# Position code added to the residual by accumulating DMAs instead of storing x with its positions

**Profiler page.** One profiled execution on the slowest core, in us unless ns is written; L12 is line 12 of the kernel. 1 busy time (PEld: TensorE's weight loads), 2 busy tenths in 40 slices (PEclk: granted clock), 3 DMA queues, 4 the chain that ended last, 5 costly groups with the idle time before them and its releaser, 6 DMA issues.

```text
span 2944.0 us, 44047 instructions; the slowest of 8 cores (2921.4 to 2944.0 us)
## 1 busy us (share of the span) xinstructions
PE 2690.0 (91%) x14892; PEld 1303.8 (44%) x14892; DVE 1721.3 (58%) x2704; ACT 775.1 (26%) x1483; POOL 458.3 (16%) x405
## 2 busy tenths in 40 slices
PE   1555999998678999999999999999999999999997
PEld 1355444444334554444444444444344444444443
DVE  6856478999486775154455455446545545545546
ACT  1367234555354554300100100103310010010013
POOL 1110033233342222000000000001400000000004
PEclk9997999999799999999999999999999999999999
DMA  9998879897637335455655644455974554554555
GB/s 223 172 281 217 172 159 198 182 181 158 175 67 189 141 142 143 72 90 97 101 86 91 109 73 87 79 101 107 254 132 72 82 77 72 81 78 72 80 78 172
DMA packets 185687, 378.47 MB, mean 129 GB/s; under 512 B 20656, under 2 KB 60400, under 8 KB 173568
## 3 DMA queue, kind: packets, MB, share of 16 engines
q0 software_dynamic: 105200, 207.63, 44.7%
q1 hardware_dynamic: 80272, 168.02, 17.9%
HBM read 508.18 MB, written 75.04 MB: 198 GB/s over the span
## 4 chain that ended last, share of the span: by engine, by line
PE 79%; DMA 10%; DVE 5%; issue 3%; ACT 1%; POOL 1%; SPq 0%; DVEq 0%; ACTq 0%; POOLq 0%
PE PS L1839 29%; PE PS L1864 28%; PE PS L1768 7%; DMA SB<-w_ada 5%; PE PS L1058 3%; PE PS L1069 3%; PE PS L1077 2%; PE PS L1883 2%; DMA rec<-SB 2%; DVE SB L863 1%; DMA SB<-ymix 1%; PE PS L1785 1%; PE PS L1125 1%; DMA SB<-w_out 1%; PE PS L469 1%
## 5 line engine op out<-in xcount | busy, mean ns | idle before, releaser
L1839 PE MATMUL PS<-SB 128*128 128x512 bf16 x4096 | 889.5, 379 | 0.0
L1864 PE MATMUL PS<-SB 128*128 128x512 bf16 x3840 | 837.2, 380 | 8.7 <-ACT SB L1962 6.9
L2098 DVE TENSOR_TENSOR SB<-PS,SB 128x512 f32<-128x512 f32 x928 | 636.0, 691 | 153.6 <-DVE SB L2098 111.5
L2084 DVE TENSOR_TENSOR SB<-SB 128x512 bf16<-128x512 f32 x256 | 181.1, 708 | 755.3 <-ACT SB L1998 755.3
L1839 PEld LDWEIGHTS PS<-SB 128*128 128x128 bf16 x4096 | 400.5, 98 | 480.9 <-issue 0.3
L1864 PEld LDWEIGHTS PS<-SB 128*128 128x128 bf16 x3840 | 375.8, 98 | 465.1 <-issue 14.4
L1998 ACT ACTIVATE SB<-PS 128x512 f32<-128x512 f32 x256 | 152.9, 598 | 1221.1 <-PE PS L1839 1221.1
L1628 POOL DMA_DIRECT2D SB<-w_ff x128 | 95.1, 743 | 1465.2 <-PE PS L1864 733.4
L1768 PE MATMUL PS<-SB 128*128 128x512 bf16 x1024 | 225.2, 381 | 8.9 <-DMA SB<-w_out 8.9
L1768 PEld LDWEIGHTS PS<-SB 128*128 128x128 bf16 x1024 | 100.3, 98 | 128.7 <-issue 12.6
L469 PE MATMUL PS<-SB 128*128 128x2 bf16 x1280 | 44.3, 164 | 82.0 <-DMA SB<-w_ada 81.8
(11 more groups left out here) (201 smaller groups left out, 2296.0 us busy)
## 6 DMA issues: line engine op xcount, KB each, us to landing
SB<-w_ff POOLq DMA_DIRECT2D x128, 1024.0 KB, 9.5
SB<-w_ada POOLq DMA_DIRECT2D x80, 512.0 KB, 11.3
SB<-xp SPq DMA_DIRECT2D x16, 1024.0 KB, 6.5
ys<-SB SPq DMA_DIRECT2D x16, 1024.0 KB, 5.5
yp<-SB SPq DMA_DIRECT2D x15, 1024.0 KB, 4.1
SB<-rec SPq DMA_DIRECT2D x32, 386.0 KB, 6.2
rec<-SB SPq DMA_DIRECT2D x16, 516.0 KB, 16.4
SB<-xs SPq DMA_DIRECT2D x8, 1024.0 KB, 43.0
```

The costliest lines, as they stand in the source:

```text
L1839: mm = e.matmul(PS[(G * 8 + i) % 4][:, :], lhsT=wv[:, k, (cc % 2) * 128:(cc % 2 + 1) * 128], rhs=HTU[u][k][:, th * 512:(th + 1) * 512], st ...
L1864: mm = e.matmul(PS[4 + n % 4][:, :], lhsT=AT[G % 2][:, cc, t * 128:(t + 1) * 128], rhs=wv[:, cc, (nb % 2) * 512:(nb % 2 + 1) * 512], start ...
L2084: done.inc(e.tensor_tensor(out=AT[G % 2][:, cc, th * 512:(th + 1) * 512], in0=R, in1=R, op=ALU.mult), ("sq", G, i))
L2098: done.inc(e.tensor_tensor(out=fsl, in0=PS[bank][:, :], in1=fsl, op=ALU.add), ("f", G, n))
```

**Old kernel.**

| | before |
|---|---|
| time, median of 3 | 2948.45 us (2948.05 to 2951.51) |
| profiled execution, its own time | 2945.56 us |
| span of the profiled core | 2944.0 us (cores 2921.4 to 2944.0) |
| TensorE busy | 2690.0 us, 91% |
| VectorE busy | 1721.3 us, 58% |
| ScalarE busy | 775.1 us, 26% |
| GpSimd busy | 458.3 us, 16% |
| chain that ended last | PE 79%, DMA 10%, DVE 5%, issue 3% |

**Task.**

```python
x = x_sample + grid_pos_embed(x_sample.shape[1])   # latent unit only; the prompt unit has none
# position code: columns 0:1024 depend on the grid row (t // 64), columns 1024:2048 on the grid column (t % 64)
h = rmsnorm(x, g_pre_mix) * (1.0 + scale_m) + shift_m
u_a, v_a, u_b = split(h @ w_in)
y_a = chunk_mlp_mixer(u_a, v_a, ...)
y_b = s5_mixer(u_b, ...)
mix = concat([rmsnorm(y_a), rmsnorm(y_b)]) @ w_out
x = x + gate_m * rmsnorm(mix, g_post_mix)           # the output stage adds here
h = rmsnorm(x, g_pre_ffn) * (1.0 + scale_f) + shift_f
x = x + gate_f * rmsnorm(square(relu(h @ w_ff1)) @ w_ff2, g_post_ffn)
```

**Change tried.** The store of unit 0's x with its positions is gone, with the wait for it ahead of unit 1's loads. In its place the column table POSC (128 x 1024) and the row table (16 x 1024, each row written 8 times) are stored once, 512 KB each, early in the start stage. The output stage loads plain x for unit 0 and GpSimd issues two accumulating DMAs per tile, 512 KB each, which add the tables to the tile in SBUF; it waits for them before its addition.

```diff
--- before.py
+++ after.py
@@ -85,7 +85,8 @@
     y_out = [dout("ys", [1024, 2048]), dout("yp", [1024, 2048])]
     ns_out = dout("ns", [128, 512])
 
-    xpos_d = scratch("xpos", [1024, 2048])
+    posc_d = scratch("posc", [128, 1024])
+    posr_d = scratch("posr", [128, 1024])
     rec1_d = scratch("rec1", [32, 128, 772])
     rec2_d = scratch("rec2", [32, 128, 864], BF16)
     ub_d = scratch("ub", [8, 128, 2048], BF16)
@@ -374,17 +375,15 @@
         for i in range(8):
             xload(e, i)
         dv, ac, pe_ = C("s_dve"), C("s_act"), C("s_pe")
+        e.wait_ge(ac.sem, ac["row"])
+        ps = C("st_pos", 16)
+        ps.inc(e.dma_start(out=posc_d, in_=POSC))
+        ps.inc(e.dma_start(out=posr_d.rearrange("(r m) x -> r m x", m=8), in_=ROWT.unsqueeze(1).to_broadcast([16, 8, 1024])), "all")
         for gt in range(8):
             e.wait_ge(ac.sem, ac["bt", gt, 1])
             C("st_bt%d" % (gt % 2), 16).inc(
                 e.dma_start(out=rec1_d[4 * gt:4 * gt + 4, :, 0:256].rearrange("g p w -> p g w"),
                             in_=BTS[gt % 2].bitcast(F32).rearrange("p (g w) -> p g w", g=4)), gt)
-        xp = C("st_xpos", 16)
-
-        def keep_x(t0, t1):
-            for gt in range(t0, t1):
-                e.wait_ge(dv.sem, dv["pos", gt])
-                xp.inc(e.dma_start(out=xpos_d[gt * 128:(gt + 1) * 128, :], in_=XS[gt]), gt)
 
         def tables(c):
             e.wait_ge(ac.sem, ac["cos", c])
@@ -392,10 +391,7 @@
                                                            in_=TAB[c % NTAB].rearrange("p (a g) w n -> p a (g w n)", a=2)), c)
 
         for c in range(8):
-            if c < 4:
-                keep_x(2 * c, 2 * c + 2)
             tables(c)
-        e.wait_ge(xp.sem, xp[7])
         e.wait_ge(pe_.sem, pe_["T", 0])
         for i in range(8, 12):
             xload(e, i)
@@ -708,6 +704,9 @@
         u, h = divmod(q, 2)
         for k in ks:
             e.wait_ge(pe_.sem, pe_["t", q, k])
+            if q == 0 and k == 0:
+                ps = C("st_pos", 16)
+                e.wait_ge(ps.sem, ps["all"])
             if q in (0, 2) and k == 0:
                 for n in range(2 if q == 0 else NTAB):
                     c = C("st_bt%d" % n if q == 0 else "st_tab%d" % ((11 + n) % NTAB), 16)
@@ -1646,7 +1645,7 @@
             if i >= 2:
                 e.wait_ge(sty.sem, sty["res", i - 2])
                 e.wait_ge(ac.sem, ac["xn", i - 2])
-            ld.inc(e.dma_start(out=XT[i % 2][:, :], in_=xrows(xpos_d if u == 0 else x_in[1], t)), ("res", i))
+            ld.inc(e.dma_start(out=XT[i % 2][:, :], in_=xrows(x_in[u], t)), ("res", i))
             if i == 0:
                 e.wait_ge(ga.sem, ga["mt", 1, 7])
                 for n in range(2):
@@ -1729,6 +1728,12 @@
         for i in range(16):
             ld = C("ld_x_%d" % (i % 2), 16)
             e.wait_ge(ld.sem, ld["res", i])
+            if i < 8:
+                pp = C("ld_pos_%d" % (i % 2), 16)
+                pp.inc(e.dma_start(out=XT[i % 2][:, 1024:2048], in_=posc_d, accum_op=ALU.add))
+                pp.inc(e.dma_start(out=XT[i % 2][:, 0:1024], in_=posr_d[16 * i:16 * i + 16, :].unsqueeze(0)
+                                   .to_broadcast([8, 16, 1024]), accum_op=ALU.add), i)
+                e.wait_ge(pp.sem, pp[i])
             e.wait_ge(dv.sem, dv["mg", i])
             done.inc(e.tensor_tensor(out=XT[i % 2][:, :], in0=XT[i % 2][:, :], in1=MIX[i % 3], op=ALU.add), ("x1", i))
         behind = {("ff2", 16, 0): (0, 1), ("ff2", 16, 1): (2, 3), ("ff1", 18, 0): (4,), ("ff1", 18, 1): (5, 6, 7)}
```

**Estimate beforehand.** Transfers were taken to bound the start stage and TensorE to pace the output stage and the rest. 2948.5 - 10 (start) + 5 (seven tiles) + 11 (first tile) = about 2955 us, range 2935 to 2990 us.

**Outcome.** Run time went up by 1.4%.

The kernel became slower: 2989.84 us (median of 6 runs, 2983.81 to 3010.26) against 2950.47 us before, a ratio of 1.014 with a 95% interval of 1.0106 to 1.0174. The profiled execution took 3010.26 us, the longest of the six. On two of its cores TensorE was granted a clock of 0.81 for some 160 us after the output stage, so it is read here by stage and not by its end. Most kernels here had some executions in which the cores of one die ran slower by some per cent; the medians include them (leaving them out moves none by more than 1.4 us), and the ratios do not.

A forecast was written before the change was run, and what follows sets the result against it.

The forecast's parts named there:

- The slow case: Output stage: an accumulating DMA at half the rate of a load costs some 7 us in each tile, 2990 us or more.
- The start stage: Start stage, where transfers are the busy party: with 8 MB of stores gone it ends 10 us earlier.
- 14 us back from the table stores: Start stage: about 14 of the 18.1 us that ScalarE waits for table stores come back on the path.
- 4 us lost to the early stores of the tables: Start stage: two new 512 KB stores among the w_ada loads that pace TensorE cost an estimated 4 us.
- The pace of the later tiles: Output stage: accumulating DMAs exceed GpSimd's 10.3 us wait by 0.7 us in each of seven tiles, 5 us.
- 11 us for a pair with its issue: Output stage: estimate for a tile's accumulating DMAs, from a plain 1 MB weight load landing in 9.5 us.
- The first tile: Output stage: first DMAs queue behind two w_ff loads, some 12 us late against about 1 us slack, 11 us lost.

**Why the prediction missed.**

**The main cause.** The kernel is slower because GpSimd waits in each of the eight tiles of unit 0 for a pair of accumulating DMAs that it can only issue after the addition of the tile before. The pair takes 14.6 us (0.6 us to the second issue, 14.0 us to its landing), and the kernel before left only 10.3 us, in which GpSimd waited for VectorE. So the additions come every 19.2 us instead of every 14.8, and the first comes 21.9 us late (figures of one core; on the eight the pace is 19.2 to 19.8 us and the first addition 20 to 24 us late). The output stage grows from 267.4 to 321.4 us. With the accumulating DMAs taken out and all else of the change kept, the stage was at 267.2 us and the kernel at 2936.79 us, faster than before by a ratio of 0.9943 (0.992 to 0.9967). With the same two DMAs kept but overwriting instead of adding, the stage was at 289.9 us: the adding makes the pace, and the first tile is late either way.

**The direction was right, the size was not.** Forecast were 2955 us (+6.5) with a range of 2935 to 2990; measured were 2989.84 us, at the edge of that range, a loss of 39 us. The slow case that the forecast named, 7 us too much in each tile for 2990 us, has the right total by luck: the excess was 4.3 us in each of seven tiles and 21.9 us in the first.

**The start stage: right in mechanism and about right in size.** Forecast were 14 us back from the table stores and 4 us lost to the early stores of the tables, 10 us in all. The 4 us was said to come from the time per MB of the stores measured before, but those took 20.7 us for 1 MB, so it was a guess. The waits of ScalarE for table stores fell from 18.1 to 2.7 us, the first transposes came 5.5 us later, and the end of the stage came 10.7 us earlier on the mean of the cores. With the accumulating DMAs left out, the kernel gained 14 us by the medians and 17 by the ratio.

**The pace of the later tiles: the failed step.** The forecast took 11 us for a pair with its issue, from a plain 1 MB weight load that lands in 9.5 us, and so put 0.7 us over the limit for each of seven tiles, 5 us. That 11 us is the price of a plain pair: with the same two DMAs overwriting instead of adding, the second landed in 10.1 us (median of the eight cores), 10.7 with the first one's issue, and the tiles came every 15.3 us, 0.5 over the old pace. So the step that failed is the price put on the adding: the forecast allowed 1.5 us for it and the issue together, and the adding alone costs 4.3 us (14.4 against 10.1 us to the landing). Each microsecond beyond the 10.3 us goes straight into the tile. The seven steps cost 30.4 us (33 on the median of the cores), not 5. That it is no fixed delay of an accumulating DMA is shown by the run that issued one per tile: it landed in 8.1 us, hid behind VectorE from the second tile on, and the kernel took 2952.79 us.

The Trainium skill, in "Collectives: The Full Stack", section "The bandwidth ceiling: the fold count and why AG ≠ RS ≠ AR", says of the collective that reduces that it is slower since the add needs two source reads, and puts it at about half the rate of the one that only copies. The trace agrees in the direction and not in the factor: the second DMA that adds lands in 14.4 us and the plain one in 10.1, a factor of 1.4, with the landing delay in both. No run shows the reads themselves.

**The first tile: the queue was seen, the size was half.** The forecast saw the first pair queue behind two w_ff loads, landing 21 us after they were issued and 12 us late, for a loss of 11 us. It was waited for until 31.0 us after they were issued (887.89 to 918.89), and the first addition came 21.9 us late; TensorE stood 18.9 us before the first transposes. With the pair issued ahead of those loads the kernel took 2980.77 us and the output stage 311.8 us, so its place in the queue is worth 9 to 10 us. The adding has little part in the rest: with plain DMAs in its place, behind the same loads, the first addition was still 20 us late. At the head of the queue it still took 19.8 us from its issue to the addition, against 15.0 us for a later pair (923.33 to 938.29). What shares the transfer engines at that moment was not tested one by one.

**What the forecast left out.** TensorE does not only wait. Its granted clock was 0.91 in the 200 us in which it waited, 0.98 before, and the mean w_out matmul took 391 ns instead of 381: 1024 of them, 10 us. This lies inside the 54 us of the stage and is no further loss where the additions set the pace.

**The sum.** Output stage +54 us, start stage -11 to -17 us: +37 to +43 us, and 39 us were measured.

**What to carry to other kernels.**

Before work is moved from a store to a DMA that another engine must wait for, write down how long that engine waits already at that point: here 10.3 us, and everything above it was paid in full, tile after tile. Price a pair of small DMAs by rows of such a pair and not by one large load, and price the adding by itself: here 8.1 us for one of 512 KB and 14.6 to 15 for two, some 4 us of it for the adding. The first tile of a stage wants a look of its own, as its DMAs share the engines with whatever was let loose at the border of the stages.

**What the runs showed of the hardware.**

- Of two DMAs of 512 KB issued 0.6 us apart on GpSimd's queue, the second lands well after the first: 7.5 and 14.4 us after their issues when they add to SBUF, 6.2 and 10.1 us when they overwrite (medians of the eight cores). An adding one alone lands after 8.1 us.
- An accumulating DMA also takes longer to issue: 0.89 and 1.31 us on GpSimd, against 0.57 and 0.62 us for the same two without the add.
- In the profiled execution of the kernel after, TensorE was granted 0.81 of its clock on cores 2 and 3 in the 160 us after the output stage, 619 matmuls there against 779 on core 5, which had 1.00, and these two ended 30 us after core 5. In that of the kernel with the first pair ahead of w_ff it was cores 4 and 5 (0.82). From 1340 us on all eight cores had 1.00 over 1560 us of dense matmuls. The Trainium skill, in "TensorE: Matmul & The Clock Gate", section "Seeing it yourself", tells of a current limit that holds a whole die at 13/16 of the clock while its load lasts. The trace agrees with the level and not with the rest, as only two cores of a die show it, for a part of the load. What chose them, and whether the pauses before it have a part in it, stays open. The kernel before shows something like it once, without those pauses: in one timed execution cores 6 and 7 had a mean granted clock of 0.966 and took some 2971 us, and the other six 0.975 to 0.979 and 2926 to 2948 us. No trace of that one was kept.
